# Re-ordering the weight stream and the last two modulation products in the prologue of a one-core transformer block

## The chip, the cores and the metric

The kernel runs on one core of a Trainium2 chip. The core has a matrix engine (TensorE, "PE" in the profile), VectorE ("DVE"), ScalarE ("ACT"), GpSimd ("POOL") and SyncE ("SP", which here only issues DMA transfers). Each engine works through its own list of instructions in order, and they meet at semaphores. The metric is the device time of one execution in microseconds, the median of the runs.

## The reference, cut to what matters

One encoder block for 512 tokens of 1024 numbers, all in float32. Six modulation vectors come from the conditioning vector `c`. The block normalises `x`, projects it, mixes with a pooling branch and a sparse attention branch, projects out with a gate, and then runs a retrieval layer (PEER) that picks 16 experts for each token and head and gathers their rows.

```python
mod = silu(c) @ ada_w + ada_b                     # 6 x 1024
sh1, sc1, g1, sh2, sc2, g2 = split(mod, 6)
h = rms_norm(x, norm1_g) * (1 + sc1) + sh1
u, q, k, v, qi, ki, wi = split(h @ w_in)
mixed = concat([pool_mixer(u), sparse_attention(q, k, v, qi, ki, wi)]) @ w_out
x = x + g1 * mixed
h2 = rms_norm(x, norm2_g) * (1 + sc2) + sh2
x = x + g2 * peer_ffn(h2)                         # 128 gathered experts per token
```

## The kernel before, in words

The work falls into a prologue (0 to about 211 us in the profiled execution), the first tile's attention, output projection and expert choice (to about 335 us), and then one long loop of 512 gathers, in which GpSimd fetches 1 MB of expert rows at a time, VectorE and TensorE use them, and the later three tiles' attention and choice are done in between, piece by piece. The 512 tokens are four tiles of 128.

The prologue streams weights through a few buffers. `ada_w` (1024 x 6144) comes as twelve chunks of 2 MB, named `("ada", 0)` to `("ada", 11)`, and `w_in` as chunks `u`, `q`, `k`, `ki` (which holds `ki` and `wi`), `v` and `qi`. The list `stream` fixes the order in which SyncE issues them and the buffer (last number) that each takes. Before a buffer is loaded again, SyncE waits for the last use of what is in it, and everything behind it in the list waits too: `load_chunk` waits for `projected` (a `w_in` chunk), `ada_made` (an ada chunk on TensorE) or `partial_ready` (an ada chunk on VectorE).

A modulation chunk is made in one of two ways. On VectorE, `ada_partial` (L1101, L1103) multiplies eight slices of the chunk by a column of silu(c) and adds them up in `partial`, 16 instructions. On TensorE, `ada_product` (L570) does this with eight matmuls of 32 columns, and ScalarE's `take_ada` (L860) copies the result to `partial`. Either way TensorE's `ada_sum` (L544, L548) then sums `partial` over the partitions. Chunks 4, 5, 10 and 11 are the gates; VectorE adds their bias (`ROW_AT`, L1189 and L1194), and signals `row_taken`.

The projections are 18 items, `ITEM`: four of `u` (items 0 to 3), four of `q`, four of `k`, `ki`, `wi`, and four of `v` (items 14 to 17). TensorE does each with eight float32 matmuls (L609), which need `hT`, the normalised and modulated `x`; the modulation of `hT` on VectorE is L1123. The tables `DVE_ADA_AT` and `SUM_AT` say behind which item a modulation chunk and its sum are done. The first gate is also multiplied into the rows of `W_out`: ScalarE scales the rows by the norm gains (L912, `gains_in`), GpSimd multiplies by the gate in six instructions (L508, `wout_gated`).

Queries and pooled activations are spilled to memory and fetched again. After the stream SyncE issues `kidxT`, the first tile's queries (`load_queries(0)`, L460), the pooled activations and the last weights `wq_sb`. The first attention matmul of TensorE (L671) waits for those queries.

## Time and profile before

| | us |
|---|---|
| median of 3 runs | 1696.96 (1694.98 to 1697.17) |
| the profiled execution, its own time | 1701.39 |
| its span, first to last instruction | 1699.5 |
| TensorE busy | 1224.5 (72%) |
| VectorE busy | 1126.6 (66%) |
| GpSimd busy | 655.4 (39%) |
| ScalarE busy | 593.9 (35%) |

The span is the time from the first to the last instruction of one execution, and what lies around it is the 1.9 us to its own time. No engine is busy throughout, so the busy times alone say little; the chain of waits, which follows the last instruction back to what released it, says in which stretch which engine counted. The granted clock of TensorE is given as a share of 2.4 GHz: 1.00 is 2.4 GHz and 0.50 is 1.2 GHz.

### The profile page before, as it was taken

How to read it: one execution, taken by the hardware profiler on the slowest of the kernel's cores; microseconds unless marked ns; L12 is line 12 of the kernel's file. 1: busy time of each engine (PE TensorE's matmuls, PEld its weight loads, DVE VectorE, ACT ScalarE, POOL GpSimd, SP SyncE). 2: the span in 40 equal slices, each digit the busy share in tenths (PEclk: the TensorE clock that was granted, in tenths of full speed). 3: DMA queues.
4: the chain of work that ended last, by engine and by line, in shares of the span. 5: the costliest groups of instructions: out<-in, count | busy, mean ns of one | idle time of the engine just before them, and what ended most of it. 6: DMA issues, size and time to landing. Idle time of an engine off the chain costs nothing.

```text
span 1699.5 us, 24565 instructions
## 1 busy us (share of the span) xinstructions
PE 1224.5 (72%) x8613; PEld 466.8 (27%) x8613; DVE 1126.6 (66%) x2912; ACT 593.9 (35%) x1599; POOL 655.4 (39%) x522
## 2 busy tenths in 40 slices
PE   3999599866877766778777757677787556656665
PEld 2454257411323431113234411132243111111110
DVE  4577737567465997774568977855689854545444
ACT  3022020134733343338333433383334332332332
POOL 0002200055345335442453345525543355555552
PEclk9899789978789997767899978789989787777766
DMA  9883530199999999998999999989999999999997
GB/s 338 313 331 119 179 125 24 66 422 421 372 406 421 419 396 390 421 420 321 389 421 421 381 385 423 421 348 386 421 416 384 369 422 421 421 420 421 421 421 315
DMA packets 109362, 608.90 MB, mean 358 GB/s; under 512 B 11432, under 2 KB 15736, under 8 KB 43192
## 3 DMA queue, kind: packets, MB, share of 16 engines
q0 software_dynamic: 73728, 536.90, 77.5%
q1 hardware_dynamic: 31752, 61.77, 10.1%
q10 hardware_dynamic: 3760, 8.65, 1.3%
q8 instruction: 70, 1.15, 0.3%
q14 instruction: 52, 0.43, 0.1%
HBM read 600.60 MB, written 6.55 MB: 357 GB/s over the span
## 4 chain that ended last, share of the span: by engine, by line
DMA 36%; PE 31%; DVE 18%; issue 7%; ACT 7%; POOL 1%; SPq 0%; DVEq 0%; ACTq 0%; POOLq 0%
DMA ring<-in_peer_uv,eidT 33%; PE H L801 7%; PE acc L817 7%; PE A L609 5%; DVE ring L1388 5%; PE B L749 3%; DVE wq_sb L1103 2%; PE acc L778 2%; ACT L1023 1%; ACT lhs L1032 1%; ACT L939 1%; PE A L709 1%; DVE prT L1299 1%; DMA ring<-in_w_in 1%; DMA ring<-in_ada_w 1%
## 5 line engine op out<-in xcount | busy, mean ns | idle before, releaser
L525 POOL DMA_INDIRECT ring<-in_peer_uv,eidT x512 | 636.0, 1242 | 863.6 <-PE acc L817 678.4
L1388 DVE SCALAR_TENSOR_TENSOR ring<-ring,hrow 128x1024 f32<-128x1024 f32 x512 | 617.4, 1223 | 352.1 <-DMA ring<-in_peer_uv,eidT 251.7
L817 PE MATMUL acc<-ring,lhs 128*32 128x256 f32 x4096 | 389.0, 463 | 407.8 <-ACT lhs L1032 403.3
L801 PE MATMUL H<-front,cst 32*32 32x512 f32 x2048 | 351.9, 765 | 6.4 <-ACT hrow L1015 1.9
L817 PEld LDWEIGHTS acc<-ring,lhs 128*32 128x32 f32 x4096 | 89.0, 118 | 819.7 <-ACT lhs L1032 738.6
L1023 ACT ACTIVATE gel<-dots 128x1 f32<-128x1 f32 x512 | 102.6, 200 | 570.8 <-DVE ring L1388 568.2
L1015 ACT ACTIVATE hrow<-H 128x512 f32<-128x512 f32 x256 | 151.5, 592 | 192.3 <-PE H L801 190.0
L1032 ACT ACTIVATE lhs<-gmask,gel 128x4 f32<-128x4 f32 x512 | 154.1, 301 | 19.2 <-DVE gmask L1363 1.4
L749 PE MATMUL B<-tile_in,wq_sb 128*128 128x128 f32 x1024 | 134.7, 289 | 0.0
L749 PEld LDWEIGHTS B<-tile_in,wq_sb 128*128 128x128 f32 x1024 | 126.1, 201 | 19.4 <-issue 18.9
L801 PEld LDWEIGHTS H<-front,cst 32*32 32x32 f32 x2048 | 43.4, 115 | 143.8 <-issue 71.3
L508 POOL TENSOR_TENSOR ring<-ring,wq_sb 128x1024 f32<-128x1024 f32 x1 | 2.4, 2423 | 159.3 <-ACT wout_sb L912 159.3
L609 PE MATMUL A<-ring 128*128 128x512 f32 x128 | 58.8, 617 | 5.8 <-DMA ring<-in_w_in 5.8
L1240 DVE CUSTOM_DVE_ANT_0 lg<-shared,A 128x128 f32<-128x128 f32 (+3 forms) x32 | 15.6, 488 | 66.3 <-PE A L671 66.2
L609 PE MATMUL A<-front,ring 128*128 128x512 f32 x128 | 59.0, 617 | 0.0
L1023 ACT ACT_TABLE_LOAD x37 | 47.5, 1283 | 0.7
L1103 DVE SCALAR_TENSOR_TENSOR wq_sb<-wq_sb,modc 128x256 f32<-128x256 f32 x70 | 45.0, 717 | 0.0
L1388 DVE DVE_READ_ACCUMULATOR ring<-ring,hrow 128x1 f32 x512 | 42.2, 82 | 0.0
L671 PE MATMUL A<-keysT,tile_in 64*128 64x128 f32 (+3 forms) x64 | 34.1, 637 | 7.7 <-DMA tile_in<-spill 7.4
L609 PEld LDWEIGHTS A<-ring 128*128 128x128 f32 x128 | 24.9, 199 | 35.3 <-issue 29.5
L709 PE MATMUL A<-wout_sb,prT 128*128 128x512 f32 x64 | 33.3, 672 | 1.3 <-ACT prT L956 1.3
L609 PEld LDWEIGHTS A<-front,ring 128*128 128x128 f32 x128 | 24.8, 198 | 28.9 <-issue 28.9
(193 smaller groups left out, 1082.6 us busy)
## 6 DMA issues: line engine op xcount, KB each, us to landing
ring<-in_ada_w SPq DMA_DIRECT2D x6, 2048.0 KB, 16.9
wq_sb<-in_ada_w SPq DMA_DIRECT2D x5, 2048.0 KB, 12.8
wq_sb<-in_peer_wq SPq DMA_DIRECT2D x4, 2048.0 KB, 16.0
ring<-in_peer_uv,eidT POOLq DMA_INDIRECT x512, 13.7
ring<-in_w_in SPq DMA_DIRECT2D x3, 2048.0 KB, 8.6
front<-in_w_in SPq DMA_DIRECT2D x2, 2048.0 KB, 10.7
shared<-in_sub_t ACTq DMA_DIRECT2D x4, 1024.0 KB, 9.8
wq_sb<-in_x SPq DMA_DIRECT2D x4, 512.0 KB, 6.7
```

The costliest lines, as they stand in the source:

```text
L525: pool.indirect_dma_start(uvbuf[t % NB], None, peer_uv[0], bass.IndirectOffsetOnAxis(ap=eidT[:, j % 2, at:at + 1], axis=0),).then_inc(uv_l ...
L609: last = mm(o, mine, every, start=(k == 0), stop=(k == KT - 1))
L671: mm(A[h % 2][:, 0:W], qT[o:o + HD, (h // 2) * P:(h // 2 + 1) * P], keysT[o:o + HD, h // 2, 0:W], start=True, stop=True).then_inc(logits, 1)
L709: last = mm(A[half][:, :], attT[:, k * P:(k + 1) * P], wout_sb[:, k, half * 512:(half + 1) * 512], start=(k == 0), stop=(k == 3))
L749: last = mm(B[:, b * P:(b + 1) * P], wq_sb[:, g, k, b * P:(b + 1) * P], h2T[:, k * P:(k + 1) * P], start=(k == 0), stop=(k == KT - 1))
L801: last = mm(H[rows, :], ident[rows, at:at + 1].broadcast_to([32, 32]), front[rows, 1 + j % 2, half * 512:(half + 1) * 512], start=True, st ...
L817: last = mm(acc[k % 2][32 * c4:32 * c4 + 32, 0:256], lhs[:, g % 2, n % 8, :], vbuf[s % NB][:, 256 * c4:256 * c4 + 256], start=(s % 32 == 0 ...
L1015: fn(hrow[:, n % 2, half * 512:(half + 1) * 512], H[:, :], ACT.Copy).then_inc(h_copied, 1)
L1023: fn(gel[:, at:at + 1], dots[:, at:at + 1], ACT.Gelu).then_inc(gelu_done, 1)
L1032: fn(lhs[:, g % 2, r8, r8:32:8], gmask[:, 32 * g + token_of(n % 32), :], ACT.Copy, scale=gel[:, at:at + 1]).then_inc(lhs_ready, 1)
L1103: ins = v.scalar_tensor_tensor(out=o, in0=w[:, k, cut], scalar=scol[:, k:k + 1], in1=o, op0=ALU.mult, op1=ALU.add)
L1388: v.scalar_tensor_tensor(out=buf, in0=buf, scalar=1.0, in1=hrow[:, n % 2, :], op0=ALU.mult, op1=ALU.mult, accum_out=dots[:, s % DB:s % DB ...
```

## The change

Six edits, all in the prologue.

1. The keys (`keysT`) and values (`vals`) become two halves of one tensor `kv`, and the weights of `u` are loaded there (buffer 5). They no longer wait for ada chunk 1 to leave buffer 0, and stand ahead of ada chunk 4 in the stream.
2. The rest of the stream is re-ordered: ada 5 ahead of `q`, `k` ahead of `ki`, and `W_out` behind ada 7.
3. Ada chunks 10 and 11 are made on TensorE behind items 16 and 18 (`PRODUCT_AT`). ScalarE copies their results. A second constant, `thirty2`, is used in their sums.
4. VectorE multiplies `W_out` by the gate behind items 14 and 15 (`GATING_AT`). GpSimd has nothing left in the prologue.
5. SyncE issues the first tile's queries, two pooled blocks and the `kidxT` copy ahead of ada 10, once item `wi` is taken.
6. ScalarE scales two rows of `W_out` behind each of items 6 to 9, in place of one behind each of 6 to 13.

```diff
-        keysT = sb("keysT", [P, 4, SEQ])
-        vals = sb("vals", [P, NT, 512])
+        kv = sb("kv", [P, 8, 512])
+        keysT = kv[:, 0:4, :]
+        vals = kv[:, 4:8, :]
...
+        thirty2 = room[:, 16128:16256]
...
-        stream = [("ada", 0, 2), ("ada", 1, 0), ("ada", 2, 1), ("ada", 3, 4), ("ada", 4, 2), ("in", "u", 0), ("in", "q", 1),
-                  ("ada", 5, 4), ("in", "ki", 3), ("ada", 6, 2), ("ada", 7, 4), ("in", "k", 0), ("ada", 8, 2), ("ada", 9, 4),
+        chunks.append(kv)
+        stream = [("ada", 0, 2), ("ada", 1, 0), ("ada", 2, 1), ("ada", 3, 4), ("in", "u", 5), ("ada", 4, 2), ("ada", 5, 4),
+                  ("in", "q", 1), ("ada", 6, 2), ("ada", 7, 4), ("in", "k", 0), ("in", "ki", 3), ("ada", 8, 2), ("ada", 9, 4),
                   ("in", "v", 1), ("ada", 10, 2), ("ada", 11, 4), ("in", "qi", 4)]
...
-        ON_PE = (1, 3)
-        DVE_ADA_AT = {0: 4, 1: 5, 2: 6, 3: 7, 12: 8, 13: 9, 14: 10, 15: 11}
+        ON_PE = (1, 3, 10, 11)
+        DVE_ADA_AT = {0: 4, 1: 5, 2: 6, 3: 7, 12: 8, 13: 9}
+        PRODUCT_AT = {16: 10, 18: 11}
         SUM_AT = {2: 4, 3: 5, 4: 6, 5: 7, 15: 8, 16: 9, 17: 10, 19: 11}
...
-        ROW_AT = {2: 0, 4: 1, 18: 2, 19: 3}
+        ROW_AT = {2: 0, 4: 1, 17: 2, 19: 3}
         MODS_AT = 17
+        GATING_AT = (14, 15)
...
-                if (kind, m) == ("ada", 8):
+                if (kind, m) == ("ada", 7):
                     w_rows = w_out[0].rearrange("(k p) n -> p k n", p=P)
...
-            item_left(sp, ITEM.index(("wi", 0)))
-            sp.dma_start(kidxT[HD:P, :], kidxT[0:HD, :]).then_inc(kidx_twice, 16)
-            load_queries(0)
-            load_pooled(0)
-            load_pooled(1)
+                    item_left(sp, ITEM.index(("wi", 0)))
+                    load_queries(0)
+                    load_pooled(0)
+                    load_pooled(1)
+                    sp.dma_start(kidxT[HD:P, :], kidxT[0:HD, :]).then_inc(kidx_twice, 16)
...
-            for half in range(2):
-                pool.wait_ge(row_taken, half + 1)
-                pool.wait_ge(gains_in, KT)
-                for part in (w_top[0], w_top[1], wout_sb):
-                    w = part[:, :, half * 512:(half + 1) * 512]
-                    nc.gpsimd.tensor_tensor(w, w, gate1[half].unsqueeze(1).broadcast_to([P, w.shape[1], 512]),
-                                            ALU.mult).then_inc(wout_gated, 1)
...
+                if n >= 2:
+                    pe.wait_ge(row_taken, n)
                 for k in range(KT):
...
+                if i in PRODUCT_AT:
+                    ada_product(PRODUCT_AT[i])
                 if i in SUM_AT:
                     ada_sum(SUM_AT[i])
...
+                if i in PRODUCT_AT:
+                    take_ada(PRODUCT_AT[i])
                 save_staged(i - 1)
-                if GAINS_AT <= i < GAINS_AT + 8:
-                    k = i - GAINS_AT
+                if GAINS_AT <= i < GAINS_AT + 4:
                     act.wait_ge(wout_in, 48)
...
+            take_ada(11)
...
+                if i in GATING_AT:
+                    half = GATING_AT.index(i)
+                    dve.wait_ge(gains_in, KT)
+                    for part in (w_top[0], w_top[1], wout_sb):
+                        w = part[:, :, half * 512:(half + 1) * 512]
+                        v.tensor_tensor(w, w, gate1[half].unsqueeze(1).broadcast_to([P, w.shape[1], 512]),
+                                        ALU.mult).then_inc(wout_gated, 1)
```

The first place is SyncE's list near the start of the prologue. Before, from ada 3 (first row) to the `q` chunk (the `front` row) and ada 5:

```order
L419 DMA ring<-in_ada_w 128x8x512
L419 DMA wq_sb<-in_ada_w 128x8x512
L419 DMA ring<-in_w_in 128x8x512
L429 DMA wq_sb<-in_const 128x1536
L430 DMA wq_sb<-in_pool_w 128x4x128
L431 DMA wq_sb<-in_pool_scale 128x512
L433 DMA wq_sb<-in_ada_b 128x512
L433 DMA shared<-in_ada_b 128x512
L436 DMA gate<-in_ada_b 32x256 x4
L419 DMA front<-in_w_in 128x8x512
```

With the change, from ada 3 to ada 4:

```order
L424 DMA ring<-in_ada_w 128x8x512
L424 DMA kv<-in_w_in 128x8x512
L457 DMA wq_sb<-in_const 128x1536
L458 DMA wq_sb<-in_pool_w 128x4x128
L459 DMA wq_sb<-in_pool_scale 128x512
L461 DMA wq_sb<-in_ada_b 128x512
L461 DMA shared<-in_ada_b 128x512
L464 DMA gate<-in_ada_b 32x256 x4
L424 DMA wq_sb<-in_ada_w 128x8x512
```

The `u` weights (`in_w_in`, first in its list) moved from behind ada 4 into the place right behind ada 3, and the small tables follow them, so that ada 4 now stands last of these.

The second place is TensorE's list from the first two `v` items (first row) to the first attention matmul (A from keys and `tile_in`). Before:

```order
L609 MATMUL A<-front,ring 128x512 x16
L548 MATMUL acc<-wq_sb 128x1 x4
L609 MATMUL A<-front,ring 128x512 x8
L548 MATMUL acc<-wq_sb 128x1 x4
L609 MATMUL A<-front,ring 128x512 x8
L544 MATMUL acc<-wq_sb 128x512 x2
L671 MATMUL A<-keysT,tile_in 128x128 x3
```

With the change, up to the first attention matmuls:

```order
L608 MATMUL A<-front,ring 128x512 x16
L545 MATMUL acc<-wq_sb 128x1 x4
L608 MATMUL A<-front,ring 128x512 x8
L569 MATMUL acc<-wq_sb,modc 32x512 x8
L545 MATMUL acc<-wq_sb 128x1 x4
L608 MATMUL A<-front,ring 128x512 x8
L541 MATMUL acc<-wq_sb 128x512
L569 MATMUL acc<-ring,modc 32x512 x8
L541 MATMUL acc<-wq_sb 128x512
L672 MATMUL A<-kv,tile_in 128x128 x3
```

Two products of eight matmuls with 32 columns (`modc` is silu(c)) came in behind the third `v` item and behind the sum of chunk 10, and the two last sums are no longer one behind the other.

The third place is VectorE's list from the partial sums of chunk 8 on, two rows to a chunk. Before:

```order
L1101 TENSOR_SCALAR wq_sb<-wq_sb,modc 128x256 x2
L1103 SCALAR_TENSOR_TENSOR wq_sb<-wq_sb,modc 128x256 x14
L1101 TENSOR_SCALAR wq_sb<-ring,modc 128x256 x2
L1103 SCALAR_TENSOR_TENSOR wq_sb<-ring,modc,wq_sb 128x256 x14
L1101 TENSOR_SCALAR wq_sb<-wq_sb,modc 128x256 x2
L1103 SCALAR_TENSOR_TENSOR wq_sb<-wq_sb,modc 128x256 x14
L1101 TENSOR_SCALAR wq_sb<-ring,modc 128x256 x2
L1103 SCALAR_TENSOR_TENSOR wq_sb<-ring,modc,wq_sb 128x256 x14
```

With the change:

```order
L1105 TENSOR_SCALAR wq_sb<-wq_sb,modc 128x256 x2
L1107 SCALAR_TENSOR_TENSOR wq_sb<-wq_sb,modc 128x256 x14
L1105 TENSOR_SCALAR wq_sb<-ring,modc 128x256 x2
L1107 SCALAR_TENSOR_TENSOR wq_sb<-ring,modc,wq_sb 128x256 x14
L1186 TENSOR_TENSOR ring<-ring,wq_sb 128x2x512
L1186 TENSOR_TENSOR hrow<-hrow,wq_sb 128x2x512
L1186 TENSOR_TENSOR wout_sb<-wout_sb,wq_sb 128x4x512
L1186 TENSOR_TENSOR ring<-ring,shared 128x2x512
L1186 TENSOR_TENSOR hrow<-hrow,shared 128x2x512
L1186 TENSOR_TENSOR wout_sb<-wout_sb,shared 128x4x512
```

Of four partial sums two are left, and the six multiplications of `W_out` (`ring`, `hrow`, `wout_sb`) stand behind them.

## Rows read from the trace of the kernel before

**Rows 1.** Page of the kernel before: chain that ended last by engine, VectorE's longest group
```profile
DMA 36%; PE 31%; DVE 18%; issue 7%; ACT 7%; POOL 1%; SPq 0%; DVEq 0%; ACTq 0%; POOLq 0%
...
L1388 DVE SCALAR_TENSOR_TENSOR ring<-ring,hrow 128x1024 f32<-128x1024 f32 x512 | 617.4, 1223 | 352.1 <-DMA ring<-in_peer_uv,eidT 251.7
```

**Rows 2.** The chain that ended last, prologue: start us, us, what
```profile
28.20 17.84 DMA ring<-in_w_in
46.09 23.66 PE A L609 x48
...
78.37 0.86 PE acc L544 x2
...
158.80 22.41 DVE wq_sb L1103 x14
181.22 7.94 DMA wq_sb<-in_ada_w
...
202.79 8.43 DMA tile_in<-spill
211.35 0.82 PE A L671 x4
...
335.25 7.27 DMA ring<-in_peer_uv,eidT
```

**Rows 3.** Timeline of SyncE's queue: start us, us, what is issued
```profile
25.47 0.77 SPq L419 DMA_DIRECT2D wq_sb<-in_ada_w  x1
...
201.66 0.37 SPq L419 DMA_DIRECT2D ring<-in_w_in  x1
```

**Rows 4.** DMA issues between 25.2 and 26.5 us: KB, us from issue to landing
```profile
wq_sb<-in_ada_w SPq DMA_DIRECT2D x1, 2048.0 KB, 15.0
```

**Rows 5.** The same view, issues between 57 and 58 us
```profile
wq_sb<-in_ada_w SPq DMA_DIRECT2D x1, 2048.0 KB, 11.6
```

**Rows 6.** Timeline of VectorE: start us, us, instructions
```profile
40.85 3.74 DVE L1123 TENSOR_SCALAR ring<-ring,modc 128x512 f32<-128x512 f32 x8
...
76.78 0.67 DVE L1189 TENSOR_TENSOR wq_sb<-wq_sb,acc 128x512 f32<-128x512 f32 x1
```

**Rows 7.** Timeline of VectorE, end of the prologue
```profile
158.71 22.48 DVE L1103 SCALAR_TENSOR_TENSOR wq_sb<-wq_sb,modc 128x256 f32<-128x256 f32 x14
...
181.86 5.62 DVE L1103 SCALAR_TENSOR_TENSOR wq_sb<-ring,modc,wq_sb 128x256 f32<-128x256 f32 x14
...
204.01 0.86 DVE L1194 TENSOR_TENSOR gate<-gate,acc 32x256 f32<-32x256 f32 x2 [1.28 <-PE acc L544]
```

**Rows 8.** Timeline of GpSimd, the first and last of six W_out scalings
```profile
159.76 2.42 POOL L508 TENSOR_TENSOR ring<-ring,wq_sb 128x1024 f32<-128x1024 f32 x1 [159.31 <-ACT wout_sb L912]
...
174.26 4.67 POOL L508 TENSOR_TENSOR wout_sb<-wout_sb,shared 128x2048 f32<-128x2048 f32 x1
```

**Rows 9.** Timeline of TensorE, prologue
```profile
35.05 3.41 PE L570 MATMUL acc<-ring,modc 128*32 128x512 f32 x16 [2.81 <-DMA ring<-in_ada_w]
...
157.91 14.00 PE L609 MATMUL A<-front,ring 128*128 128x512 f32 x32
...
182.97 9.75 PE L609 MATMUL A<-front,ring 128*128 128x512 f32 x16
...
193.36 7.12 PE L609 MATMUL A<-front,ring 128*128 128x512 f32 x16
...
202.88 1.10 PE L544 MATMUL acc<-wq_sb 128*128 128x512 f32 x2 [1.54 <-DVE gate L1194]
...
241.84 5.33 PE L759 MATMUL acc<-ring 128*128 128x384 f32 x16
```

**Rows 10.** Timeline of ScalarE: the copy behind a product on TensorE
```profile
38.53 0.60 ACT L860 ACTIVATE wq_sb<-acc 128x512 f32<-128x512 f32 x1 [7.29 <-PE acc L570]
```

**Rows 11.** Busy us by stretch; the three last columns are clock, DMA, GB/s
```profile
51.00:52.00 1.00, 1.00 (x3) 0.35 (x2) 0.86 (x4) 0.00 (x0) 0.00 (x0) 0.63 1.02 371
211.30:223.00 11.70, 11.25 (x41) 8.49 (x42) 2.37 (x16) 5.42 (x24) 0.00 (x0) 0.50 0.98 363
```

More of the change, by code:

```diff
@@ L204, in hymba_block @@
         x_in = [sem(f"x_in{j}") for j in range(NT)]
-        chunk_in = [sem(f"chunk_in{b}") for b in range(5)]
+        chunk_in = [sem(f"chunk_in{b}") for b in range(6)]
         pool_in = sem("pool_in")
@@ L472, in load_x @@
                 sp.dma_start(xts[j % 2], x_pooled[j]).then_inc(xt_loaded[j % 2], 16)
-            item_left(sp, ITEM.index(("wi", 0)))
-            sp.dma_start(kidxT[HD:P, :], kidxT[0:HD, :]).then_inc(kidx_twice, 16)
-            load_queries(0)
-            load_pooled(0)
-            load_pooled(1)
+            for n, (kind, m, o) in enumerate(stream):
+                load_chunk(n)
+                if (kind, m) == ("in", "u"):
+                    sp.dma_start(bands, const[:, NCST:].rearrange("p (b n) -> p b n", b=12)).then_inc(pool_in, 16)
+                    sp.dma_start(poolw, pool_w[0].rearrange("g c d -> c g d")).then_inc(pool_in, 16)
+                    sp.dma_start(pscale, pool_scale[0:1, :].broadcast_to([P, 512])).then_inc(pool_in, 16)
+                    for half in range(2):
+                        sp.dma_start(gate1[half], ada_b[0:1, 2 * D + 512 * half:2 * D + 512 * half + 512].broadcast_to([P, 512])).then_inc(
+                            gate_bias_in, 16)
+                    for c4 in range(4):
+                        sp.dma_start(gate2[32 * c4:32 * c4 + 32, :],
+                                     ada_b[0:1, 5 * D + 256 * c4:5 * D + 256 * c4 + 256].broadcast_to([32, 256])).then_inc(gate_bias_in, 16)
+                if (kind, m) == ("ada", 7):
+                    w_rows = w_out[0].rearrange("(k p) n -> p k n", p=P)
+                    for to, k in ((w_top[0], 0), (w_top[1], 2), (wout_sb[:, :, :], 4)):
+                        sp.dma_start(to, w_rows[:, k:k + to.shape[1], :]).then_inc(wout_in, 16)
+                if (kind, m) == ("ada", 9):
+                    sp.wait_ge(turned, TURN_X)
+                    load_wq(0)
+                if (kind, m) == ("in", "v"):
+                    sp.wait_ge(mixed, NT)
+                    load_wq(2)
+                    sp.wait_ge(projected, items_until("k"))
+                    sp.dma_start(x_raw, x[0].rearrange("(j p) n -> p j n", p=P)).then_inc(x_raw_in, 16)
+                    item_left(sp, ITEM.index(("wi", 0)))
[3 more added lines that the diff above has]
+                    sp.dma_start(kidxT[HD:P, :], kidxT[0:HD, :]).then_inc(kidx_twice, 16)
             load_wq(1)
@@ L502, in _ @@
         def _(pool):
-            for half in range(2):
-                pool.wait_ge(row_taken, half + 1)
-                pool.wait_ge(gains_in, KT)
-                for part in (w_top[0], w_top[1], wout_sb):
-                    w = part[:, :, half * 512:(half + 1) * 512]
-                    nc.gpsimd.tensor_tensor(w, w, gate1[half].unsqueeze(1).broadcast_to([P, w.shape[1], 512]),
-                                            ALU.mult).then_inc(wout_gated, 1)
             pool.wait_ge(projected, ITEMS)
@@ L543, in ada_sum @@
                         pe.wait_ge(row_taken, GATES.index(a))
-                    last = mm(acc[0][:, :], ones[:, :], partial[:, a % 2, :], start=True, stop=True)
+                    last = mm(acc[0][:, :], thirty2 if a in ON_PE else ones[:, :], partial[:, a % 2, :], start=True, stop=True)
                 else:
@@ L1074, in _ @@
             step(v.memset(ones[:, :], 1.0))
-            step(v.memset(quads, 1.0 / 32))
+            step(v.memset(thirty2, 1.0 / 32))
             v.memset(lhs[:, :, :, :], 0.0).then_inc(lhs_zero, 1)
```

30 lines of the change are left out of this document (4 added, 26 removed).

## The prediction

> **What bounds the kernel now.** I read the page first, then the chain that ended last, then the timelines of the queue and of each engine in the prologue. The page says that no engine is the bound throughout: of the chain, 36% is DMA and 31% TensorE [rows 1]. So the place of the change decides. From the first gather at 335.25 us on, the chain is gathers and what uses them, a loop that the change does not touch; it starts when the first tile's experts are known. Before that the chain is one path without slack, so whatever shortens it should pass through to the end, us for us. It shows three things that the change bears on [rows 2]:
>
> - The `u` weights: issued at 28.20, landed 17.84 us later, and only then TensorE starts its items, at 46.09.
> - The end of the prologue: 22.41 us of partial sums on VectorE (chunk 8), then a wait of 7.94 us for ada chunk 10, whose buffer had been held by chunk 8.
> - 8.43 us for the first tile's queries, issued only at 202.79 behind all of it. The first attention matmul starts at 211.35.
>
> **The head: `u` sooner.** In the order of SyncE's list `u` now stands where ada 4 stood, and waits for no buffer. Ada 4 was issued at 25.47 and landed 15.0 us later, at 40.5 [rows 3, 4]; it was itself issued after a short wait, so `u` should land at 40.5 or a little sooner. What is late next is `hT`: VectorE's first modulation starts at 40.85 and the eight take 3.74 us, so the first slice is there at 41.4 [rows 6], and the others come 0.47 us apart, quicker than TensorE needs them. TensorE starts at about 41.5 in place of 46.09: -4.6 us.
>
> Two corrections. Ada 4 and the tables now land behind `u`, so chunk 6, which waits for chunk 4's partial sum, may come later. Chunk 6 was issued after 57 us and landed 11.6 us later, at 69.1 [rows 5]. VectorE then had its partial sum and took the first gate row from 76.78 to 77.45 [rows 6], for which the second gate's sum on TensorE waits; TensorE came to that at 78.37 [rows 2]. Were chunk 6 to land at 69.1 again, some 6.2 us of partial sum and 0.7 of gate row would end at 76.0, and TensorE, 4.6 us sooner, would be there at 73.8: a stall of 2.2 us. With `q` alone ahead of it in the queue it lands sooner. Bounds 0 and 2.2, and I take +1.0. The second is the clock. Before, TensorE started the `u` items at the lower level (1.2 GHz) after the wait for its weights, and the granted clock rose only within the slice 51 to 52 us [rows 11]: some 5.3 us at half speed, 2.7 us lost. Now that wait is 4.6 us shorter. Bounds 0 and -2.7; I take -1.0. The head gives -4.6 + 1.0 - 1.0 = -4.6 us.
>
> **The middle** (items `q`, `k`, `ki`) is TensorE back to back in the chain before, so it only shifts. ScalarE's doubled `W_out` scalings lie beside it: ScalarE waits for each of TensorE's items, and does not stand in the chain there. Were that cover gone, four more scalings of 1024 elements would each cost about what VectorE takes for that size, 1.2 us [rows 1].
>
> **The tail.** Before, the first `v` item starts at 157.91 [rows 9] and the attention at 211.35 [rows 2]: 53.4 us. VectorE's fourteen instructions for chunk 8 took 22.48 us, those for chunk 9 took 5.62, the same work [rows 7]. The slow stretch lies over GpSimd's six scalings, 159.76 to 178.93 [rows 8]. The quick one lies behind them. GpSimd's work is gone now, so chunk 8 should also take some 6 us with its first two instructions: done at 159.8, and chunk 9 at 166.1. Chunk 10's load is then issued at 159.8 and lands 7.9 us later, at 168; chunk 11's is issued at 166.1 and lands at 174.
>
> What TensorE does from the first `v` item to the attention now, all dense:
> - four `v` items: 14.00 for two and 7.12 each for two at the upper clock level [rows 9]: 28.2. The third took 9.75 before, as it came after a stall at the lower clock.
> - four sums of about 0.9 (the last took 1.10 with its tail [rows 9]): 3.6.
> - two products of chunks 10 and 11. One took 3.41 in a stretch at the lower level [rows 9]; at the upper level I estimate half, 1.7, so 3.4 for both. Bounds 3.4 and 6.8; I take 3.4, as TensorE has been dense before them.
> - two new waits. Product 11 writes the bank that the third gate's sum is in, so it waits for VectorE's bias rows, 0.86 [rows 7]; what is behind it on TensorE is the last sum and the attention. The last sum waits for ScalarE's copy, 0.60 [rows 10]. With hand-overs: 1.7.
> - VectorE adds the fourth gate's rows (0.86 again) before the first attention bias. Before, this lay under the wait for the queries; now it is in the way for about 0.7.
>
> Sum: 28.2 + 3.6 + 3.4 + 1.7 + 0.7 = 37.6 in place of 53.4: -15.8 us. The attention starts at about 190 us.
>
> Nothing else is late, as far as rows tell. The queries are issued once `wi` is taken, near 154, and take 8.43: there at 162. VectorE's `W_out` scalings are eight times 128x1024 elements; an instruction of that size with two inputs takes 1.22 us [rows 1], so 9.8 us, done near 176, while the first to need `W_out` runs after the attention, beyond 200. Were that cover gone it would cost up to 9.8. The `qi` weights are now issued when product 11 is done, near 188, and needed near 220. Before it was 201.66 [rows 3] and 241.84 [rows 9]. 32 us are left where a chunk in a full queue took 15.0 [rows 4].
>
> **The attention's clock.** From 211.3 to 223 us the granted clock was 0.50, and TensorE was busy for 11.25 of 11.70 us [rows 11]. It had gone down in the wait for the queries. Now the attention follows dense work at the upper level. Bounds 0 and half of 11.7, -5.9; I take -1.5, nearer to 0, since the row shows that even busy attention work does not raise the clock, so it will likely fall again soon after the start. Part 4 (PE-mode transpose) of "TensorE: Matmul & The Clock Gate" in the Trainium skill says that transposes do not count as activity for the clock in the way other matmuls do. The row agrees in that a busy stretch with transposes in it stayed low; by that rule the term could be 0 and the time 1676.5, by the row's upper bound 1671.
>
> **The sum.** -4.6 - 15.8 - 1.5 = -21.9 us. Against the profiled execution: span 1699.5 to 1677.6, own time 1701.4 to 1679.5. That execution was 4.4 us over the median of the runs shown; against the median, 1697.0 - 21.9 = 1675.0 us.
>
> **The rivals.**
> - *The head gives nothing.* `u` lands later than 40.5, or the gate row stalls TensorE by all it gained. For it: `u` and the tables now share the queue without a gap, and the gate row's slack was under 1 us. Against it: ada 4's landing in the same place. Then -15.8 - 1.5: 1679.5.
> - *VectorE stays slow.* Its 22.48 us came not from GpSimd but from something that is still there. Then chunk 8 is done at 176.6, chunk 9 at 182.8, the third `v` item ends near 185, product 10 near 186, the fourth item near 194, and with sums and product 11 the attention starts near 200.5: about 11 us gained there, 12.5 with the clock: 1684.5. Against it: chunk 9's 5.62 right after GpSimd ended.
> - *The clock stays up.* Both clock terms at their far ends: -1.7 and -4.4 more: 1669.
> - *Nothing comes of it*: the first gather is held by something else that does not move. The chain shows no such thing: 1697.
> - *Slower.* The gather loop of 1364 us starts earlier but runs longer, because TensorE, which is 31% of the chain [rows 1], is granted less clock there. It decides from the point where the loop grows by more than 21.9 us, 1.6% of 1364, so TensorE's part of it (some 420 us at that share) must get 5% longer. A growth of 2% would give 1702. For it: TensorE's large share. Against it: nothing in the loop is changed.
>
> **How the numbers follow.** Chances: my forecast 0.64, the head gives nothing 0.13, VectorE stays slow 0.08, the clock stays up 0.10, nothing comes of it 0.02, slower 0.03. A measurement of this kernel can tell about 0.2%, 3.4 us, from no change. Faster by more than that: 0.64 + 0.13 + 0.08 + 0.10 = 0.95; within it 0.02; slower 0.03. The forecast's own range is 1671 to 1680. The low end of the full range, 1668, takes in the clock's case; the high end, 1682, takes in the head's case with both products at the lower clock level (+3.4, part of it).
>
> **What would show each step.** In the profile after: the `u` items start near 41.5; the chunk 6 sum and the gate row around 74 with TensorE waiting at most 2 us there; VectorE's fourteen instructions for chunk 8 take 5.6 us; GpSimd has no work before the gathers; `v` items without a gap; attention from about 190, and its clock not 0.50 from the first us; first gather near 313. I would be wrong if chunk 8 still took over 10 us, if product 10 or 11 waited for its weights, if an L749 or `qi` matmul now waited for a load, or if the loop from the first gather to the end took other than 1364 us by more than 3.

## The result, and the profile after

The changed kernel takes 1681.13 us (median of 4, 1678.24 to 1684.2), the kernel before 1696.24 us (median of 4): a ratio of 0.9896, 95% interval 0.9878 to 0.9914, that is 15 us by the medians and 17.6 us by the ratio. The forecast was 1675.0 us and 21.9 us; the range 1668 to 1682 holds the result, 0.9 us below its high end. The profiled execution has a span of 1676.4 us, and it was the quickest of the four.

The chain that ended last (start us, us, what) in the profile after, from the `u` weights' place to the first gather:

```profile
39.53 12.47 DMA wq_sb<-in_ada_w
...
58.21 9.39 DMA wq_sb<-in_ada_w
...
73.78 0.61 DVE wq_sb L1200
...
154.36 13.93 PE A L608 x32
...
187.75 1.96 PE acc L569 x16
...
191.54 0.42 DVE gate L1205
...
315.03 7.78 DMA ring<-in_peer_uv,eidT
```

Of the pieces in [rows 2], the transfer of the `u` weights, the partial sum of 22.41 us, the transfer of chunk 10 and that of the queries are gone. In the head the transfers of chunks 4 and 6 stand in their place (12.47 and 9.39 us). In the second profile the chain goes through TensorE's own items there, from 43.19 to the second gate's sum. The first gather is issued at 315.03 in place of 335.25 [rows 2], 20.2 us sooner. SyncE's queue (start us, us, what is issued), beside [rows 3]:

```profile
20.36 5.18 SPq L424 DMA_DIRECT2D kv<-in_w_in  x1
25.58 5.00 SPq L457 DMA_DIRECT2D wq_sb<-in_const  x1
...
39.53 0.42 SPq L424 DMA_DIRECT2D wq_sb<-in_ada_w  x1
...
154.62 0.35 SPq L440 DMA_DIRECT2D tile_in<-spill  x1
...
160.75 0.39 SPq L424 DMA_DIRECT2D wq_sb<-in_ada_w  x1
167.05 0.38 SPq L424 DMA_DIRECT2D ring<-in_ada_w  x1
189.72 0.37 SPq L424 DMA_DIRECT2D ring<-in_w_in  x1
```

The `tile_in` row is the first tile's queries. The `u` weights were on their way 19.4 us, so they landed at 39.8; chunk 6 was issued at 58.21 and landed 9.4 us later, at 67.6 (the two rows, DMA issues by window, beside [rows 4, 5]):

```profile
kv<-in_w_in SPq DMA_DIRECT2D x1, 2048.0 KB, 19.4
```

```profile
wq_sb<-in_ada_w SPq DMA_DIRECT2D x1, 2048.0 KB, 9.4
```

Chunk 4 was issued at 39.53, in place of 25.47 [rows 3]: SyncE issues in order, and the small tables, from 25.58 on, took it until then.

VectorE's timeline in the head and at the end of the prologue, beside [rows 6, 7]:

```profile
42.02 3.74 DVE L1127 TENSOR_SCALAR ring<-ring,modc 128x512 f32<-128x512 f32 x8
...
52.02 0.62 DVE L1105 TENSOR_SCALAR wq_sb<-wq_sb,modc 128x256 f32<-128x256 f32 x2 [5.67 <-DMA wq_sb<-in_ada_w]
...
73.70 0.68 DVE L1200 TENSOR_TENSOR wq_sb<-wq_sb,acc 128x512 f32<-128x512 f32 x1
```

```profile
155.10 5.62 DVE L1107 SCALAR_TENSOR_TENSOR wq_sb<-wq_sb,modc 128x256 f32<-128x256 f32 x14
...
161.39 5.62 DVE L1107 SCALAR_TENSOR_TENSOR wq_sb<-ring,modc,wq_sb 128x256 f32<-128x256 f32 x14
166.94 1.22 DVE L1186 TENSOR_TENSOR ring<-ring,wq_sb 128x1024 f32<-128x1024 f32 x1
...
173.68 2.28 DVE L1186 TENSOR_TENSOR wout_sb<-wout_sb,shared 128x2048 f32<-128x2048 f32 x1
...
191.54 0.86 DVE L1205 TENSOR_TENSOR gate<-gate,acc 32x256 f32<-32x256 f32 x2 [3.94 <-PE acc L541]
...
192.99 0.29 DVE L1251 CUSTOM_DVE_ANT_0 lg<-shared,A 128x128 f32<-128x128 f32 x1 [0.15 <-DVE shared L1233]
```

The 52.02 row is the start of chunk 4's partial sum, for which VectorE waited 5.67 us. In the kernel before the same sum started no later:

```profile
51.28 0.62 DVE L1101 TENSOR_SCALAR wq_sb<-wq_sb,modc 128x256 f32<-128x256 f32 x2
```

Chunk 8 takes what chunk 9 takes, 5.62 us; the six `W_out` multiplications run from 166.94 to 175.96, 9.0 us, and nobody waits for them. GpSimd has no row before 315.03. TensorE's timeline in the same two stretches, beside [rows 9]:

```profile
34.37 3.64 PE L569 MATMUL acc<-ring,modc 128*32 128x512 f32 x16 [3.70 <-DMA ring<-in_ada_w]
37.93 3.57 PE L545 MATMUL acc<-wq_sb 128*128 128x1 f32 x16
42.71 22.38 PE L608 MATMUL A<-kv,ring 128*128 128x512 f32 x48 [1.20 <-DVE ring L1127]
...
74.52 1.10 PE L541 MATMUL acc<-wq_sb 128*128 128x512 f32 x2 [0.81 <-DVE wq_sb L1200]
```

```profile
154.29 14.00 PE L608 MATMUL A<-front,ring 128*128 128x512 f32 x32
...
175.98 1.92 PE L569 MATMUL acc<-wq_sb,modc 128*32 128x512 f32 x16
...
187.75 1.92 PE L569 MATMUL acc<-ring,modc 128*32 128x512 f32 x16 [1.02 <-DVE gate L1205]
190.38 1.12 PE L541 MATMUL acc<-wq_sb 128*128 128x512 f32 x2 [0.71 <-ACT wq_sb L861]
191.43 0.49 PE L672 MATMUL A<-kv,tile_in 64*128 64x128 f32 x4
...
202.01 3.73 PE L779 MATMUL acc<-ring,fin 128*128 128x512 f32 x4
```

A float32 matmul of the program stands in these rows as two instructions, so a product of eight is an x16. The `u` items start at 42.71. The two products took 1.92 us each, at the upper clock level. Product 11 waited 1.02 us for VectorE's gate rows, the last sum 0.71 us for ScalarE's copy, and the second gate's sum at 74.52 had waited 0.81 us for the first gate row.

### The profile page after: what moved, and what is told of

Read it like the earlier page. It is cut to its first block, busy times and chain, and to the rows that moved or that the text cites. A ratio compares the mean times of both kernels' runs of the same rounds, so it can differ in the third digit from the quotient of the medians.

```text
span 1676.4 us, 24598 instructions
## 1 busy us (share of the span) xinstructions
PE 1225.1 (73%) x8645; PEld 465.6 (28%) x8645; DVE 1106.7 (66%) x2886; ACT 594.9 (35%) x1601; POOL 625.6 (37%) x516
## 3 DMA queue, kind: packets, MB, share of 16 engines
q1 hardware_dynamic: 31752, 61.77, 10.2%
## 4 chain that ended last, share of the span: by engine, by line
DMA 36%; PE 30%; DVE 15%; issue 7%; ACT 7%; SPq 2%; POOL 2%; DVEq 0%; ACTq 0%; POOLq 0%
DMA ring<-in_peer_uv,eidT 35%; PE H L802 7%; PE acc L818 7%; PE A L608 5%; DVE ring L1399 4%; PE B L750 3%; PE acc L779 2%; POOL ring L522 2%; ACT L1027 1%; DMA wq_sb<-in_ada_w 1%; ACT L943 1%; ACT lhs L1036 1%; SPq L424 1%; DVE prT L1310 1%; ACT gel L1027 1%
## 5 line engine op out<-in xcount | busy, mean ns | idle before, releaser
L522 POOL DMA_INDIRECT ring<-in_peer_uv,eidT x512 | 625.4, 1221 | 1029.4 <-PE acc L818 686.3
L802 PE MATMUL H<-front,cst 32*32 32x512 f32 x2048 | 356.2, 774 | 6.3 <-ACT hrow L1019 1.7
L672 PE MATMUL A<-kv,tile_in 64*128 64x128 f32 (+3 forms) x64 | 30.6, 571 | 1.4 <-DVE small L1251 1.4
L608 PE MATMUL A<-kv,ring 128*128 128x512 f32 x64 | 29.4, 620 | 1.2 <-DVE ring L1127 1.2
L608 PE MATMUL A<-ring 128*128 128x512 f32 x64 | 28.1, 592 | 0.0
L1238 DVE MAX8 small<-shared 128x8 f32<-128x256 f32 (+2 forms) x48 | 26.7, 556 | 0.1
## 6 DMA issues: line engine op xcount, KB each, us to landing
wq_sb<-in_peer_wq SPq DMA_DIRECT2D x4, 2048.0 KB, 15.4
```

Source lines behind the costliest of these rows:

```text
L522: pool.indirect_dma_start(uvbuf[t % NB], None, peer_uv[0], bass.IndirectOffsetOnAxis(ap=eidT[:, j % 2, at:at + 1], axis=0),).then_inc(uv_l ...
L608: last = mm(o, mine, every, start=(k == 0), stop=(k == KT - 1))
L672: mm(A[h % 2][:, 0:W], qT[o:o + HD, (h // 2) * P:(h // 2 + 1) * P], keysT[o:o + HD, h // 2, 0:W], start=True, stop=True).then_inc(logits, 1)
L802: last = mm(H[rows, :], ident[rows, at:at + 1].broadcast_to([32, 32]), front[rows, 1 + j % 2, half * 512:(half + 1) * 512], start=True, st ...
```

## The experiments

Three chips were used, and each ratio is to the kernel before on the same chip. "First gather" is the start of GpSimd's first gather in the profile. "Loop" is the rest of the span behind it.

### The changed kernel and the kernel before, again

No edit.

> The changed kernel once more, unaltered. In its first profile the first gather started 20.2 us sooner than before (315.03 against 335.25), but the medians were only 15.1 us apart. Theory 1: the loop behind the first gather takes the same time in both kernels and only varies between executions by a few us, as the profiled executions show (1361.4 us here, 1364.3 before). Then the difference of the medians with more runs is 18 to 22 us (ratio 0.987 to 0.9895). Theory 2: the loop gives part back, whatever the cause; then the difference stays at 13 to 17 us (ratio 0.990 to 0.9925), with the first gather again near 315.

> The kernel before once more, unaltered, for a second profile of it. Both theories: first gather at 335.2, ratio to itself 1.000 within 0.001. Theory 1: its loop takes between 1358 and 1367 us, overlapping the changed kernel's. Theory 2: its loop is 3 to 6 us shorter than that of the changed kernel's second profile.

> The changed kernel unaltered, to be compared with the version above on one chip and to give a third profile. Theory 1: first gather between 313.5 and 316.5, depending on how long TensorE stayed at its lower clock in the head (u items starting anywhere from 41.4 to 43.2), the loop behind it 1361 to 1368 us, ratio to before 0.988 to 0.991. Theory 2 (the loop gives part of the gain back): the loop is longer than in the two profiles of the kernel before (1362.3 and 1364.3).

| | median us | ratio to before (95%) | first gather | loop |
|---|---|---|---|---|
| before, first profile | 1696.24 | | 335.25 | 1364.3 |
| before, again | 1698.8 | 0.9995 (0.9976 to 1.0013) | 333.74 | 1362.3 |
| changed, first | 1681.13 | 0.9896 (0.9878 to 0.9914) | 315.03 | 1361.4 |
| changed, again | 1682.65 | 0.9906 (0.9884 to 0.9928) | 316.22 | 1362.2 |
| changed, third | 1681.2 | 0.9896 (0.9872 to 0.9920) | 316.71 | 1357.0 |

The loop in busy us by stretch (the last three columns are clock, DMA share, GB/s), from the first gather to the end; the kernel before, and then the changed kernel's first profile:

```profile
335.25:1699.50 1364.25, 947.56 (x7544) 309.30 (x7540) 916.89 (x2203) 535.79 (x1487) 636.03 (x512) 0.82 0.99 401
```

```profile
315.03:1676.40 1361.37, 949.41 (x7544) 309.18 (x7540) 917.12 (x2203) 535.39 (x1487) 625.38 (x512) 0.82 0.99 402
```

The loops of the changed kernel, 1357.0 to 1362.2, are not longer than those of the kernel before, 1362.3 and 1364.3. Over all the profiles of this study, whatever the first gather's start, the loop took 1356.5 to 1367.7, and it varies more between executions than the first gather does (315.03 to 316.71 in the changed kernel). So the first gather's start is the sharper measure: 334.5 on average before and 316.0 after, 18.5 us sooner. The third profile's first gather and loop lie just outside what was expected of them (313.5 to 316.5, and 1361 to 1368).

The profiles don't refute theory 2 at its small end, though. The three profiled executions of the changed kernel were the quickest, second and quickest of the runs beside them, so their loops are on the short side. As an estimate, the medians less the mean first gather and the 1.8 us outside the span leave a loop of 1363.3 to 1364.9 us in the changed kernel and of 1359.9 to 1363.8 in the kernel before.

By the medians of the two repeats the changed kernel is 17.5 and 18.2 us quicker (beside 1700.16 and 1699.41 us on their chips), by the three ratios 16.0 to 17.7. Theory 1 had asked for 18 to 22 us in the first repeat, theory 2 for 13 to 17. The median's 17.5 lies between the two, the ratio's 16.0 in theory 2's range, and the interval (12 to 20 us) overlaps both. Whether the loop gives back 1 to 2 us is not decided.

### Who held VectorE up

GpSimd multiplies again in the changed kernel (edits 4 and 6 undone):

```diff
             pool:
+            for half in range(2):
+                pool.wait_ge(row_taken, half + 1)
+                pool.wait_ge(gains_in, KT)
...
             vector:
-                if i in GATING_AT:
...
             scalar:
-                if GAINS_AT <= i < GAINS_AT + 4:   # two rows each
+                if GAINS_AT <= i < GAINS_AT + 8:   # one row each
```

> The changed kernel with edits 4 and 6 undone: GpSimd multiplies W_out by the gate again, ScalarE scales one row behind each of items 6 to 13. Theory 1 (GpSimd's multiplications held VectorE up): VectorE's fourteen instructions for chunk 8 take 22 to 23 us again, in place of 5.62, chunk 10 is loaded 17 us later, and the attention starts near 201, 9 to 11 us later than the 191.4 of the changed kernel: ratio to before 0.995 to 0.997. Rival (VectorE was slow for another reason, or the slowness is hidden behind the v items now): chunk 8 takes 5.6 us or the attention stays within 2 us of 191.4.

Measured: 1694.12 us, ratio 0.9968 (0.9954 to 0.9982), first gather 327.32. VectorE's sum of chunk 8 and then chunk 9 in that kernel, and GpSimd's first and last multiplication:

```profile
154.91 22.48 DVE L1116 SCALAR_TENSOR_TENSOR wq_sb<-wq_sb,modc 128x256 f32<-128x256 f32 x14
...
178.06 5.63 DVE L1116 SCALAR_TENSOR_TENSOR wq_sb<-ring,modc,wq_sb 128x256 f32<-128x256 f32 x14
```

```profile
155.96 2.43 POOL L513 TENSOR_TENSOR ring<-ring,wq_sb 128x1024 f32<-128x1024 f32 x1 [155.51 <-ACT wout_sb L923]
...
170.46 4.67 POOL L513 TENSOR_TENSOR wout_sb<-wout_sb,shared 128x2048 f32<-128x2048 f32 x1
```

22.48 us again, to the digit of [rows 7], while GpSimd works from 155.96 to 175.13, and 5.63 right behind. TensorE's first attention matmul starts at 203.86, 12.4 us later; expected were 9 to 11. The whole time grows by 11.5 us. Edit 6 was undone with edit 4 here, but ScalarE's last scaling ended at 155.8, so it does not lie over the slow stretch.

The other way round, edits 4 and 6 alone in the kernel before:

```diff
-            pool: six tensor_tensor of W_out
+            vector: if i in GATING_AT (14, 15): the same six
+            scalar: two rows of W_out behind each of items 6 to 9
```

> The kernel before with edits 4 and 6 alone: VectorE multiplies W_out behind items 14 and 15, GpSimd does nothing in the prologue; stream, products and queries as before. Theory 1 (GpSimd's multiplications were the largest single brake): chunk 8's fourteen instructions take 5.6 us, chunk 11 is summed by about 189.5 in place of 201.6, the queries land near 198.5, and the first gather comes 11 to 13 us sooner than the 333.7 to 335.3 of the kernel before; time 10 to 13 us less. Rival (it pays only together with the other edits): 0 to 5 us less.

Measured: 1686.9 us, ratio 0.9923 (0.9899 to 0.9947), first gather 322.98, 11.5 us sooner than the mean of the kernel before; by the medians the time is 12.5 us less. VectorE's rows, and TensorE's first attention matmul:

```profile
158.09 5.63 DVE L1095 SCALAR_TENSOR_TENSOR wq_sb<-wq_sb,modc 128x256 f32<-128x256 f32 x14
...
164.38 5.63 DVE L1095 SCALAR_TENSOR_TENSOR wq_sb<-ring,modc,wq_sb 128x256 f32<-128x256 f32 x14
...
183.24 5.63 DVE L1095 SCALAR_TENSOR_TENSOR wq_sb<-ring,modc,wq_sb 128x256 f32<-128x256 f32 x14
```

```profile
198.53 0.80 PE L664 MATMUL A<-keysT,tile_in 64*128 64x128 f32 x4 [1.91 <-DMA tile_in<-spill]
```

Chunk 11 is summed at 188.9 and the attention starts at 198.53, both as expected. So this edit by itself brings over half of what the whole change brings, and it holds in both directions.

### The products on TensorE

```diff
-        ON_PE = (1, 3, 10, 11)
-        DVE_ADA_AT = {0: 4, 1: 5, 2: 6, 3: 7, 12: 8, 13: 9}
-        PRODUCT_AT = {16: 10, 18: 11}
+        ON_PE = (1, 3)
+        DVE_ADA_AT = {0: 4, 1: 5, 2: 6, 3: 7, 12: 8, 13: 9, 14: 10, 15: 11}
+        PRODUCT_AT = {}
```

> The changed kernel with edit 3 undone: chunks 10 and 11 are summed on VectorE behind items 14 and 15, with the W_out multiplications behind them. Theory 1 (the products on TensorE are worth little by themselves, since VectorE freed of GpSimd is quick enough): VectorE is done with all near 191, and the first attention bias comes 0 to 3 us later than the 193.0 of the changed kernel; the time grows by 0 to 3 us. Rival (moving the products to TensorE is what shortened the tail, since VectorE was the chain there): 8 us or more later, as two partial sums cost VectorE 12.4 us and the products cost TensorE 3.8.

Measured: 1683.8 us, ratio 0.9908 (0.9881 to 0.9936), against 0.9906 of the changed kernel on that chip. The first attention bias came at 194.73 in place of 192.93 in the repeat on that chip, the first gather at 318.83, 2.6 us later. The rival's 8 us are out. What the products bring is 2 to 3 us at the first gather and too little to measure in the time.

### The early queries

Edit 5 undone in the changed kernel (the diff), and edit 5 alone in the kernel before (its reverse, there):

```diff
                     (behind x_raw, ahead of ada 10)
-                    item_left(sp, ITEM.index(("wi", 0)))
-                    load_queries(0); load_pooled(0); load_pooled(1); kidxT copy
...
             (behind the stream)
+            item_left(sp, ITEM.index(("wi", 0)))
+            kidxT copy; load_queries(0); load_pooled(0); load_pooled(1)
```

> The changed kernel with edit 5 undone: the first tile's queries, the pooled blocks and the kidxT copy are issued behind the qi weights at the end of the stream. Theory 1 (the fetch stands on the path): the queries are issued near 190.5, when product 11 has freed the last buffer, and land some 8.4 us later, so TensorE's first attention matmul starts near 199 in place of 191.4, and the first gather comes 5 to 7 us later (near 321.5); the time grows by 5 to 7 us. Rival (by now the last sum and VectorE's gate rows cover the fetch): first gather within 2 us of 315 to 316.

> The kernel before with edit 5 alone: the first tile's queries, two pooled blocks and the kidxT copy are issued ahead of ada 10. Theory 1: the attention waits for the last sum and VectorE's gate rows alone, its first bias comes near 205.5 in place of 211 to 212, and the first gather 5 to 6.5 us sooner. Rival (something else was ready as late as the queries): less than 2 us.

Without it, the changed kernel takes 1689.78 us, ratio 0.9956 (0.9938 to 0.9974), first gather 322.21, 6.2 us later than the mean of 316.0. TensorE waits for the fetch:

```profile
198.55 0.80 PE L672 MATMUL A<-kv,tile_in 64*128 64x128 f32 x4 [7.69 <-DMA tile_in<-spill]
```

Alone in the kernel before, 1693.72 us, ratio 0.9969 (0.9949 to 0.9989), first bias 205.30 and first gather 328.54, 6.0 us sooner. At the first gather both are as theory 1 had it. In the time the first is not quite: 0.9956 beside the changed kernel's 0.9896 to 0.9906 is 8 to 10 us more, where 5 to 7 were expected, and the interval of 3 us to either side does not tell them apart.

### The head

```diff
-        stream = [..., ("ada", 3, 4), ("in", "u", 5), ("ada", 4, 2), ("ada", 5, 4),
+        stream = [..., ("ada", 3, 4), ("ada", 4, 2), ("in", "u", 0), ("ada", 5, 4),
```

> The changed kernel with edit 1 undone: the u weights go to buffer 0 behind ada chunk 1 and stand behind ada 4 in the stream. Theory 1: TensorE's first u item starts at 46 again in place of 42.7 to 43.2, and what the head of the changed kernel gained is lost: first gather 2.5 to 4 us later than 315 to 316, the time up by 2.5 to 4 us. Rival (the early start is given back whole by the wait for the first gate row and by the clock): first gather less than 1 us later.

Measured: 1685.97 us, ratio 0.9928 (0.9904 to 0.9953), `u` items from 47.27 (46 was expected), first gather 319.69, 3.7 us later than the mean of 316.0. So the early `u` weights bring 3.7 us, and not nothing, beside a kernel whose items start 1.2 us later than those of the kernel before.

Why not the 4.6 of the forecast, the profiles tell together. Two chains meet in the head, at TensorE's sum of the second gate: TensorE's own items, and VectorE's first gate row behind chunk 6. For each profile: where the `u` items start, when VectorE's gate row is done, how long TensorE then waited for it, and where the first `v` item starts.

| kernel | `u` items from | gate row done | wait | first `v` item |
|---|---|---|---|---|
| before | 46.09 | 77.45 | 0 | 157.91 |
| before, again | 45.91 | 76.47 | 0 | 156.94 |
| changed, first | 42.71 | 74.38 | 0.81 | 154.29 |
| changed, again | 43.19 | 74.29 | 0 | 154.23 |
| changed, third | 43.29 | 74.06 | 0 | 154.51 |
| queries late (same head) | 41.36 | 73.73 | 1.36 | 153.66 |

The start varies with TensorE's clock. The sums of chunks 2 and 3, ahead of `hT`, are the last thing before the `u` items now. TensorE's timeline of them in the kernel before (again) and in the kernel with the late queries, then its wait for the gate row in the latter:

```profile
38.66 3.57 PE L548 MATMUL acc<-wq_sb 128*128 128x1 f32 x16
45.91 14.27 PE L609 MATMUL A<-ring 128*128 128x512 f32 x28 [3.68 <-DMA ring<-in_w_in]
```

```profile
38.01 2.15 PE L545 MATMUL acc<-wq_sb 128*128 128x1 f32 x16
41.36 22.54 PE L608 MATMUL A<-kv,ring 128*128 128x512 f32 x48 [1.20 <-DVE ring L1127]
...
73.88 1.10 PE L541 MATMUL acc<-wq_sb 128*128 128x512 f32 x2 [1.36 <-DVE wq_sb L1200]
```

3.57 and 2.15 us for the same sixteen instructions; in the changed kernel's first profile 3.57 (37.93, above). The granted clock goes with it: from 36 to 42 us it is 0.50 in each of the three profiles of the changed kernel, and 0.78 in that of the late queries. In the kernel before this made no difference, since TensorE waited for `u` until 45.9. With `u` there at 39.8 it moves the start by nearly 2 us. But little of that comes through: whoever starts early waits for the gate row, and by the first `v` item all four are within 0.9 us of each other.

What holds the gate row at about 74 is chunk 4, by the chain of the first profile: issued only behind the tables, at 39.53, summed from 52.02, and only then is chunk 6 issued. The chains of the late queries' profile and of two below (`banks`, `banks_rows`) go the same way. Chunk 4 ahead of the tables was not run.

### Three versions that aim lower

Products 10 and 11 into bank B, the last sum into bank H, both products one item sooner:

```diff
-        PRODUCT_AT = {16: 10, 18: 11}
+        PRODUCT_AT = {15: 10, 16: 11}
-        SUM_AT = {..., 17: 10, 19: 11}
+        SUM_AT = {..., 17: 10, 18: 11}
-        ROW_AT = {2: 0, 4: 1, 17: 2, 19: 3}
+        ROW_AT = {2: 0, 4: 1, 17: 2, 18: 3}
+        made_in = lambda a: B if a >= 10 else acc[0]
+        row_in = lambda a: H if a == 11 else acc[0]
...
-                    if GATES.index(a) >= 1:
+                    if GATES.index(a) in (1, 2):
...
-                if n >= 2:
-                    pe.wait_ge(row_taken, n)
```

> A version that aims below the changed kernel: products 10 and 11 are made behind items 15 and 16 into PSUM bank B, and the sum of chunk 11 into bank H, so that neither product 11 nor the last sum waits for a bank or a copy; the last sum stands behind item 17 with no product between. Theory 1 (those waits, 1.0 and 0.7 us, and VectorE's last gate rows in front of the first attention bias are on the path): the first attention bias comes at 189 to 190 in place of 193.0, the first gather 3 to 4 us sooner, near 312; time 3 to 4 us less than the changed kernel's. Rival (the attention is bound by something that does not move, or the clock takes it back): 0 to 1 us.

Measured: 1680.69 us, ratio 0.9901 (0.9873 to 0.9929), first bias 191.82 and first gather 313.73. The expectation of 3 to 4 us was too high: the bias came 1.1 us sooner than in the repeat, the first gather 2.3 us sooner than the mean of 316.0, and the ratio is no other than the changed kernel's. The two waits are gone, but VectorE's gate rows now stand one behind the other ahead of the bias:

```profile
189.49 0.84 DVE L1204 TENSOR_TENSOR gate<-gate,acc 32x256 f32<-32x256 f32 x2 [7.39 <-PE acc L543]
190.36 0.86 DVE L1204 TENSOR_TENSOR gate<-gate,H 32x256 f32<-32x256 f32 x2
...
191.82 0.29 DVE L1250 CUSTOM_DVE_ANT_0 lg<-shared,A 128x128 f32<-128x128 f32 x1 [0.15 <-DVE shared L1232]
```

Then ada 6 ahead of the `q` weights as well:

```diff
-                  ("in", "q", 1), ("ada", 6, 2), ("ada", 7, 4), ...
+                  ("ada", 6, 2), ("in", "q", 1), ("ada", 7, 4), ...
```

> The version above, and in the stream ada 6 ahead of the q weights. Theory 1 (TensorE waits 0.8 to 1.0 us for the first gate row because chunk 6 lands behind q, at 67.6): chunk 6 lands near 66, TensorE finds the gate row ready at its second gate's sum, and all that follows is about 1 us sooner: first gather near 311. Rival: q then lands too late for item 4, and TensorE waits there instead for 1 us or more.

Measured: 1675.07 us, ratio 0.9860 (0.9832 to 0.9888), first gather 311.35, 2.4 us sooner than in the version before; by the medians 5.6 us less, with intervals that overlap. Chunk 6 landed 7.9 us behind its issue at 57.64, at 65.5; VectorE's gate row was done at 72.37 and TensorE, which had started the `u` items at 41.64, found it ready. `q` was no hindrance. The size is not cleanly measured: this execution also started the `u` items 1.6 us sooner than the profile of the version before (43.24). The late queries' profile, which started at 41.36, had its gate row at 73.73 and its first `v` item at 153.66, and here they are at 72.37 and 152.29, 1.4 us sooner.

Last, the two late gate rows behind the attention's last bias:

```diff
-        ROW_AT = {2: 0, 4: 1, 17: 2, 18: 3}
+        ROW_AT = {2: 0, 4: 1}
...
+                    if j == 0 and i == ATT + 9:
+                        take_row(2)
+                        take_row(3)
```

> The version with banks B and H and ada 6 ahead of q, and VectorE's third and fourth gate rows moved from ahead of the first tile's attention to behind its last bias, where VectorE waits for TensorE for 2.9 us in the kernel before. Theory 1 (those rows stand between the last sum and the first bias): the first bias comes 1.4 to 1.8 us sooner than 189.4, the first gather near 309.5 to 310.5; the time is 5 to 7 us under the changed kernel's. Rival: the rows now delay the first output projection or pool projection, and the first gather is where it was, 311.4, or later.

Measured: 1675.3 us, ratio 0.9859 (0.9833 to 0.9886), beside the changed kernel's 1681.2 and 0.9896 on the same chip: 5.9 us less by the medians, with intervals that still touch (0.9872 is the low end of the changed kernel's). First bias 188.50, first gather 310.52. VectorE's rows:

```profile
188.50 0.29 DVE L1255 CUSTOM_DVE_ANT_0 lg<-shared,A 128x128 f32<-128x128 f32 x1 [8.22 <-PE A L672]
...
195.10 0.83 DVE L1162 TENSOR_TENSOR gate<-gate,acc 32x256 f32<-32x256 f32 x2
195.96 0.86 DVE L1162 TENSOR_TENSOR gate<-gate,H 32x256 f32<-32x256 f32 x2
```

The bias comes 0.9 us sooner than in the version before, less than expected, as VectorE now waits for TensorE's matmul (the 8.22 us in its row); the gate rows from 195.10 on end at 196.82, and VectorE's next work then waits 1.25 us for TensorE, so they hold nobody up. The first gather is 0.8 us sooner than in the version before (309.5 to 310.5 was expected), and the ratio is the same. By its median this is the quickest of the kernels measured on its chip.

## Why the prediction was right, and what was off

The main mechanism was right: the three stalls of the prologue went, and nearly all of the gain passed through the loop. The sizes were off to the hopeful side, and one term, the attention's clock, brought nothing. The sum was 21.9 us, of which 18.5 us arrived at the first gather on average and 16.0 to 17.7 in the time by the ratios. The means of the two profiles before and of the three after, by stretch:

| stretch | forecast | before | after | measured |
|---|---|---|---|---|
| to the first `v` item | -4.6 | 157.4 | 154.3 | -3.1 |
| first `v` item to first bias | -15.8 | 54.1 | 38.7 | -15.4 |
| first bias to first gather | -1.5 | 123.0 | 122.9 | 0.0 |
| sum | -21.9 | | | -18.5 |

- **The `u` weights** landed at 39.8 (forecast 40.5 or sooner). The next thing late was, as forecast, `hT`, but at 42.0 to 42.5 and not 40.85. This step was off in its size: I took the modulation's start from one execution, in which TensorE's sums before it ran partly at the upper clock level. Three of three profiles of the changed kernel had them at the lower one. The step "TensorE starts at about 41.5" measured 42.7 to 43.3: -3.4 to -2.6 us in place of -4.6 against the kernel before, whose start is set by the transfer.
- **The gate row's stall**: +1.0 forecast; 0.81, 0 and 0 in the three profiles, in which TensorE came later than forecast, and 1.36 in the one in which it came when forecast.
- **The clock behind it**: -1.0 forecast. The first three items took 22.38 us, in place of 23.66 [rows 2]: -1.3. By the first `v` item the head had given 3.6 us in the first pair of profiles (157.91 and 154.29), and 3.1 between the means, where 4.6 were forecast. So the head as a whole was 1.5 us too large. Its terms were added as if they stood alone, but what an early start or the clock gives before 74 is then waited for at the gate row. That row is no sooner because chunk 4's issue, behind the tables, came at 39.53.
- **Chunk 8** in 5.62 us, its cause shown in both directions. Section "SBUF: two separate sides" of "SBUF — State Buffer" in the Trainium skill says that VectorE and GpSimd share a pair of ports, as an exclusive lock held for a whole instruction, when a VectorE instruction has two inputs in SBUF and GpSimd reads SBUF too. The traces agree: VectorE lost 16.9 us over 19.2 us of GpSimd's work, in the kernel before and again with `W_out` back on GpSimd. They don't show the lock itself.
- **The tail**: 37.6 us forecast, 38.7 measured from the first `v` item to the first bias (154.29 to 192.99). The products were 1.92 each for 1.7: the 3.41 us that were halved [rows 9] had a granted clock of 0.55, and a product wholly at 0.50 took 3.64. The waits were 1.02 and 0.71 for 1.7 with hand-overs. VectorE's rows, the constants of the bias and hand-overs took 1.5 us between the last sum and the first bias, where I had 0.7; this term was mis-sized. Before, that distance was 54.2, so 15.5 us came of it, for 15.8.
- **The attention's clock**: -1.5 forecast, nothing measured. From the first bias to the pool projection the profiles took 10.7 before, and 9.0, 10.6 and 10.2 after. Granted clock from 193 to 197 us in the first profile after and in the second:

```profile
193.00:197.00 4.00, 3.61 (x17) 2.63 (x18) 1.77 (x12) 3.26 (x15) 0.00 (x0) 0.88 1.05 400
```

```profile
193.00:197.00 4.00, 3.72 (x12) 2.49 (x12) 1.41 (x10) 2.56 (x11) 0.00 (x0) 0.56 1.05 398
```

  So the upper level lasts until 196 in one, and goes within the us from 193 to 194 in the other. A busy attention did not keep it up, in any profile. This is what Part 4 (PE-mode transpose) of "TensorE: Matmul & The Clock Gate" in the Trainium skill leads one to expect, and what the row of before had shown. The gain was then given back in the pool projection, which began at the lower level (from 202.01 the two groups of four took 3.73 and 2.24 us in the first profile, where one of dense work takes 1.88). To the end of these two groups the stretch took 15.7 and 15.4 us before, and 14.6, 15.9 and 16.1 after. By the first gather the first profile is 0.9 us ahead of the mean before and the repeats 0.3 and 0.5 us behind it, so the means are equal (the table). This step failed: the clock was up at the start of the attention as forecast, and it was worth nothing by the end of the projection.
- **The rivals.** "VectorE stays slow" was what its experiment reproduced, at 1694 us. "The head gives nothing" is refuted with 3.7 us (its time is 1697.0 - 17.3 = 1679.7, not the 1679.5 written). "The clock stays up" did not happen. "Slower", by way of a longer loop, did not either. One sign of being wrong did come up: a loop other than 1364 by more than 3, with 1357.0 in the third profile. But the kernel before with the early queries alone has 1356.5, so the loop scatters by more than that sign allowed for.

The edits' worths at the first gather, each undone alone and against the mean of 316.0: `W_out` 11.3, queries 6.2, `u` weights 3.7, products 2.8. They add up to 24 us where the whole brings 18.5, so they overlap; which with which was not run. `W_out` and the queries alone, each in the kernel before, brought 11.5 and 6.0.

What stays open: the 1 to 2.5 us between the first gather's gain and the gain by the ratios. The loop scatters by 11 us over the profiles, and no run tells whether its mean differs by so little. Open too is what chunk 4 ahead of the tables would bring.

## What to carry to other kernels

Look for a long VectorE stretch whose instructions took several times their usual duration, and see what GpSimd did in it: two engines on one job can be slower than one engine on both. Issue a small fetch when its data is ready, ahead of large transfers that wait for buffers. When a transfer is taken off the path, cost what is late next from more than one execution, as a wait hides how much the work under it varies. And read what moves back in the queue when something moves forward: here chunk 4 was issued 14 us later than before.

## What the runs showed of the hardware

- VectorE's fourteen 128x256 multiply-adds took 22.48 us beside GpSimd's multiplications and 5.62 without, the same in four profiles with the overlap (the kernel before twice, with the early queries alone, and the changed kernel with `W_out` on GpSimd). VectorE did GpSimd's six instructions in 9.0 us, GpSimd took 19.2.
- TensorE's sixteen instructions with one column each took 1.95 us or 3.57 us, by the granted clock (0.50 throughout in the latter).
- The granted clock differs between executions of the same head: from 36 to 42 us it was 0.78 or 0.50, and the items started at 40.9 to 41.6 (three profiles) or at 42.7 to 43.3 (six).
- The attention, entered at the upper level, fell to 0.50 within 2 to 5 us, with TensorE busy for 3.4 to 3.7 of the 4 us from 193 on.
- Eight matmuls of 32 columns by 512 took 3.64 us at the lower clock level and 1.92 at the upper.
